# Hybrid decoder layer on one core: GpSimd without splits, and the last tile's routing ahead of the other tiles' gather

## The chip, the cores and the metric

One core of a Trainium2 chip (trn2) runs one kernel launch. The metric is the device time of a launch in microseconds (us); several runs of each kernel are given, and one further execution was recorded by the hardware profiler. Engines are named as in the profile: PE is TensorE (PEld its weight loads), DVE is VectorE, ACT is ScalarE, POOL is GpSimd, and SP issues most of the DMAs.

## The reference

One decoder layer over 512 tokens of width 1024, all in float32:

```python
x = x + mixer(rmsnorm(x, norm1_g))          # three mixers, merged by gates, then @ w_o
h = rmsnorm(x, norm2_g)
g_p, g_idx = top_k(softmax(h @ w_grp + b_grp), 1)       # one of 4 expert groups
e_val, e_idx = top_k((h @ w_exp + b_exp)[group g_idx], 2)   # two of its 4 experts
gate = softmax(e_val) * g_p
for e in range(16):
    out += gate[:, e] * ((silu(h @ w1[e]) * (h @ w3[e])) @ w2[e])
result = rmsnorm(x + out, final_g)
```

w1 and w3 are 1024x512 for each expert and w2 is 512x1024. Each token goes to two experts of 16.

## The kernel before

**Precision.** Every large product is made of three matmuls (`three`, L1423 to L1427): a float32 operand is split into a hi half (a copy that is rounded) and a lo half (the rest), and hi*hi, hi*lo and lo*hi are added in PSUM. The hi half of a weight is made by ScalarE (`hi_sub`, L561), the lo half by VectorE (`lo_sub`, L902), in pieces of 128x1024 called subs here; each has one of 4 slots. The semaphores `hi_made`, `lo_made` and `sub_used` count subs in order. Raw weights come by SP in chunks of two subs into a ring of 6, and a chunk of the ring is loaded anew when `lo_made` says that its subs are split.

**Stages.** The mixer is a list of jobs (L52) up to `w_o`, whose second half is done tile by tile (a tile is 128 of the 512 tokens, L1514 to L1542). Behind each tile, `x_mid(t)` adds the residual (DVE, L1129), `turn_mid(t)` transposes the rows (PE, L1459), `copy_x_t(t)` brings them to SBUF (ACT, L752) and `route(t)` multiplies them by the router's weights (PE, L1468); `square_of`, `root_of`, `inverse_root` and `h2_of` normalise the tile, `h2_hi` and `h2_lo` split it, and `store_h2` writes it to DRAM (POOL queue, L470).

**Choice and ranks.** `logits_of(t)` scales the logits (L1145). For tiles 0 to 2 together, `choose_group` and `choose_expert` (L1154 to L1170) are a row of small VectorE ops, each of which waits for the one before (`link`, L895); tile 3 has its own `choose` (L1174 to L1192). `ranks_of` (L1478) counts, by matmuls with a triangular matrix, the place that each token has in its expert's list. `slots_of` (L1198 to L1203) turns the ranks of the first two experts into one-hots.

**The first experts.** The rows of experts 0 and 1 are not fetched by a DMA; they are gathered by matmuls of h2 with the one-hots: `gather` (L1588, tiles 0 to 2, in two halves of the width) and `gather_late` (L1599, tile 3, in four quarters). Each quarter is split by `sel_hi` (ACT, L788) and `sel_lo` (DVE, L1252), and quarter q with sub q of w1 is one step of the first w1 product (`w1_of`, L1667, with `by_quarters`). w3 follows with subs 4 to 7, then `hid_of` (L1263) forms the hidden block and `turn_hid` (L1625) transposes it. From there the loop over the experts runs (`body`).

**The order around the change** is written by hand, one list for each engine; an engine does its list in order, and whatever stands behind a wait waits too. GpSimd makes the lo halves of subs 1, 2 and 3 of w1 (`first_lo`, L472 to L477), between its stores of h2; VectorE passes them on by raising `lo_made` behind `sel_lo(1)` to `sel_lo(3)` (L1274). VectorE makes sub 0 (`moe_lo(i0, 0, c0, 0)`, L1233), 4 to 7 and the rest. The lists of tokens of the other experts come from `list_tokens` (L1608), a product of `rank_hot` (L1277) and `token_of`, and land in `table` (L1284), by which GpSimd then fetches the rows of experts 2 and up (`load_block`, L494). ScalarE does the two exps of the gates' softmax (L782, L783) ahead of `sel_hi`; their inputs are made by VectorE (`soft_in`, L1242) ahead of `sel_lo`.

TensorE's list between the w_o product and the loop:

```python
ranks_of(range(TT - 1), 0, False)
turn_mid(3)
gather(0, range(1))
route(3)
gather(0, range(1, TT - 1))
gather(1, range(TT - 1))
ranks_of(late, 1, True)
for q in range(4):
    gather_late(q)
w1_of(0, False, i0, 0, first=True)
list_tokens()
w3_of(0, False, i0, 0, 4, first=True)
```

Of the kernel before, what the change touches and what calls it, by code (L numbers as in the profile page):

```python
# [89 lines left out]
def trunk(nc, x, norm1_g, w_in, conv_a_w, w_a_out, conv_b_w, conv_b_b, lru_wa, lru_ba, lru_wx,  # L90
# [24 lines left out]
    with ExitStack() as ctx:  # L115
# [26 lines left out]
        inv_cnt = sb("inv_cnt", [P, 4, 16])  # L142
# [18 lines left out]
        rank_of = sb("rank_of", [P, 2, TT])  # L161
# [3 lines left out]
        xtra_n = sb("xtra_n", [1, 8])  # L165
# [4 lines left out]
        rows = sg[0:NROWS, 0, 0:P]  # L170
        xtra = sg[0:1, 0, P:2 * P].rearrange("p (a e) -> p a e", e=NE)
# [239 lines left out]
        def _(pool):  # L411
# [17 lines left out]
                           allow_small_or_imprecise_dtypes=True).then_inc(s("iotas"), 1)  # L429
            nc.gpsimd.iota(token_no[:, :], pattern=[[P, TT]], base=-SEQ, channel_multiplier=1,  # L430
# [41 lines left out]
            def first_lo(k):  # L472

                pool.wait_ge(hi_made, MIX_SUBS + k + 1)
                c, slot = MIX_CHUNKS + k // 2, (MIX_SUBS + k) % SUB_SLOTS
                nc.gpsimd.tensor_tensor(w_lo[:, slot, :, :], raw[:, c % RAW_SLOTS, 2 * (k % 2):2 * (k % 2) + 2, :],
                                        w_hi[:, slot, :, :], SUB).then_inc(s("pool_lo"), 1)  # L477

            for t in range(TT - 1):
                store_h2(t)  # L480
            first_lo(1)
            first_lo(2)
            store_h2(TT - 1)
            first_lo(3)
# [72 lines left out]
        def _(act):  # L557
# [332 lines left out]
        def _(dve):  # L890
# [62 lines left out]
            dve.wait_ge(s("iotas"), 9)  # L953
# [21 lines left out]
            V.memset(cnt[:, 3, :], 1.0)  # L975
# [186 lines left out]
            def choose_expert(ts, k):  # L1162
                if k:
                    link(V.scalar_tensor_tensor(out=rt[:, 8, ts, :], in0=rt[:, 10, ts, :], scalar=-3.0 * BIG, in1=rt[:, 8, ts, :],
                                                op0=MUL, op1=ADD))
                link(V.tensor_reduce(r1[:, 2 + k, ts], rt[:, 8, ts, :], AX_X, ALU.max))
                link(V.tensor_tensor(rt[:, 9, ts, :], rt[:, 8, ts, :], wide(r1[:, 2 + k, :], ts, NE), ALU.is_equal))
                link(V.tensor_tensor(rt[:, 9, ts, :], rt[:, 9, ts, :], e_no[:, ts, :], MUL))
                link(V.tensor_reduce(r1[:, 4, ts], rt[:, 9, ts, :], AX_X, ALU.min))
                link(V.tensor_tensor(rt[:, 10 + k, ts, :], e_no[:, ts, :], wide(r1[:, 4, :], ts, NE), ALU.is_equal))  # L1170
# [23 lines left out]
            def slots_of(ts, rows):  # L1194
# [23 lines left out]
            h2_of(1)  # L1218
            x_mid(2)
            h2_lo(1)  # L1220
# [19 lines left out]
            V.tensor_tensor(rt[:, 13, :, 0:NG], lg, wide(r1[:, 0, :], all_t, NG), SUB).then_inc(s("soft_base"), 1)  # L1240
            dve.wait_ge(s("soft_base"), 1)
            V.tensor_tensor(r1[:, 5, :], r1[:, 3, :], r1[:, 2, :], SUB).then_inc(s("soft_in"), 1)  # L1242
# [34 lines left out]
            V.tensor_tensor(rank_hot[:, :, :, :].rearrange("p k t s -> p (k t) s"),  # L1277
                            slot_iota[:, :].unsqueeze(1).to_broadcast([P, 2 * TT, P]),
                            rank_of[:, :, :].rearrange("p k t -> p (k t)").unsqueeze(2).to_broadcast([P, 2 * TT, P]),
                            ALU.is_equal).then_inc(s("rank_hot"), 1)  # L1280
# [12 lines left out]
            def blocks_of_extras():  # L1293

                link(V.tensor_scalar(cnt[:, 1, :], count, float(P), None, ALU.is_gt))
                for k in (2, 3):
                    link(V.scalar_tensor_tensor(out=cnt[:, 1, :], in0=count, scalar=float(k * P), in1=cnt[:, 1, :],
                                                op0=ALU.is_gt, op1=ADD))
                link(V.tensor_tensor_scan(cnt[:, 2, :], cnt[:, 3, :], cnt[:, 1, :], 0.0, MUL, ADD))
                link(V.tensor_tensor(cnt[:, 5, :], cnt[:, 2, :], cnt[:, 1, :], SUB))  # L1300

            def positions():
                V.tensor_tensor(rt[:, 5, :, :], rc[:, 3, :, :], rank, ADD)
                link(V.scalar_tensor_tensor(out=cnt[:, 5, :], in0=cnt[:, 5, :], scalar=float(P), in1=cnt[:, 0, :], op0=MUL, op1=ADD))
                link(V.scalar_tensor_tensor(out=rt[:, 4, :, :], in0=rank, scalar=float(P),
                                            in1=cnt[:, 5, :].unsqueeze(1).to_broadcast([P, TT, NE]), op0=ALU.is_ge, op1=MUL))
# [113 lines left out]
        def _(pe):  # L1420
# [66 lines left out]
            for j, (kind, arg, n) in enumerate(JOBS):  # L1487
# [26 lines left out]
                if kind == "w_o" and arg == 1:  # L1514
# [253 lines left out]
```

## Time and profile before

| what | value |
|---|---|
| runs (us) | 807.24, 808.91, 808.90 |
| median | 808.9 |
| profiled execution, its own time | 807.41 |
| its span, first to last instruction | 805.7 |
| mean granted TensorE clock | 0.98 |
| PE busy | 764.7 us (95% of the span) |
| DVE busy | 573.5 us (71%) |
| ACT busy | 451.8 us (56%) |
| POOL busy | 57.5 us (7%) |

The profiled execution takes 807.41 us, of which 805.7 lie between its first and its last instruction. Times in the rows further down are us from the start of that span. A busy PE is one that has matmuls under way; how fast these are depends on the granted clock, of which 1.00 is 2.4 GHz and 0.50 is 1.2 GHz. The w_o product ends at about 473, the loop over the experts begins at about 508, and what the change touches lies between the two, but for some buffers and constants.

### The profile page before, as it was taken

Reading aid. Unit: us, or ns where it says so; the run is one execution under the profiler, and the core shown is the slowest. Engines: PE = TensorE matmul, PEld = TensorE weight load, DVE = VectorE, ACT = ScalarE, POOL = GpSimd, SP = SyncE. Lnnn points to the kernel's source line nnn. Section 1 sums busy time; section 2 is a strip of 40 time slices with the busy share of each in tenths; the row PEclk is TensorE's granted clock in tenths of the full one; section 3 lists DMA queues with packets and bytes.
Section 4 is the critical chain, followed back from the end, with each engine's and each line's share of the span. In section 5 each row is a group of like instructions: output and inputs, shape, how many; then the busy total and the mean of one; then the engine's idle time right before and its main releaser. Section 6 shows DMA issues by size and latency. Waiting matters only on the chain.

```text
span 805.7 us, 9827 instructions
## 1 busy us (share of the span) xinstructions
PE 764.7 (95%) x3532; PEld 637.3 (79%) x3532; DVE 573.5 (71%) x694; ACT 451.8 (56%) x539; POOL 57.5 (7%) x75
## 2 busy tenths in 40 slices
PE   4999999999999999999999979999999999999980
PEld 4888888888888888888888868788888888888860
DVE  5617475235479747398255577899999999999985
ACT  6421334223455344657232544888888888888852
POOL 1100100000000000000001021101101111110021
PEclk9999999999999999999999988999999999999995
DMA  9723724233331332413237203999999999999955
GB/s 345 236 66 105 272 69 157 78 105 105 104 105 53 110 110 69 156 52 116 95 104 258 109 27 140 339 400 407 391 406 396 412 394 406 383 404 390 371 184 208
DMA packets 53410, 173.96 MB, mean 216 GB/s; under 512 B 4245, under 2 KB 6949, under 8 KB 46144
## 3 DMA queue, kind: packets, MB, share of 16 engines
q1 hardware_dynamic: 46192, 148.65, 49.7%
q0 software_dynamic: 7008, 24.81, 8.4%
q8 instruction: 22, 0.36, 0.2%
q14 instruction: 12, 0.10, 0.0%
q10 hardware_dynamic: 176, 0.05, 0.0%
HBM read 164.51 MB, written 16.27 MB: 224 GB/s over the span
## 4 chain that ended last, share of the span: by engine, by line
PE 94%; DVE 2%; DMA 2%; issue 1%; ACT 0%; ACTq 0%; POOL 0%; POOLq 0%; DVEq 0%
PE ps L1425 29%; PE ps L1427 29%; PE ps L1426 29%; PE ps L1617 2%; PE ps L1588 1%; PE ps L1468 1%; PE ps L1625 1%; DMA raw<-expert_rows,pos_i 1%; DMA sg<-in_norm_g_dram 1%; PE ps L1459 1%; PE ps L1431 1%; DVE m L1404 0%; DMA expert_rows<-td 0%; ACTq L290 0%; DVE sg L1170 0%
## 5 line engine op out<-in xcount | busy, mean ns | idle before, releaser
L902 DVE TENSOR_TENSOR w_lo<-raw,w_hi 128x1024 fp32r<-128x1024 f32 (+1 forms) x272 | 324.4, 1220 | 178.1 <-ACT w_hi L561 171.8
L561 ACT ACTIVATE w_hi<-raw 128x1024 fp32r<-128x1024 f32 (+1 forms) x275 | 288.3, 1059 | 228.0 <-PE ps L1427 225.3
L1425 PE MATMUL ps<-w_hi,h_hi 128*128 128x512 f32 x448 | 177.7, 397 | 0.3 <-DVE h_lo L1267 0.3
L1425 PE MATMUL ps<-h_hi,w_hi 128*128 128x512 f32 x448 | 174.5, 389 | 1.0 <-DVE h_lo L949 1.0
L1427 PE MATMUL ps<-w_hi,h_lo 128*128 128x512 f32 x448 | 174.8, 390 | 0.0
L1426 PE MATMUL ps<-w_lo,h_hi 128*128 128x512 f32 x448 | 174.5, 389 | 0.0
L1426 PE MATMUL ps<-h_lo,w_hi 128*128 128x512 f32 x448 | 174.3, 389 | 0.0
L1427 PE MATMUL ps<-h_hi,w_lo 128*128 128x512 f32 x448 | 174.3, 389 | 0.0
L1425 PEld LDWEIGHTS ps<-h_hi,w_hi 128*128 128x128 f32 x448 | 84.1, 188 | 18.9 <-issue 1.2
L1427 PEld LDWEIGHTS ps<-w_hi,h_lo 128*128 128x128 f32 x448 | 84.1, 188 | 17.8
L1427 PEld LDWEIGHTS ps<-h_hi,w_lo 128*128 128x128 f32 x448 | 84.1, 188 | 17.6
L1425 PEld LDWEIGHTS ps<-w_hi,h_hi 128*128 128x128 f32 x448 | 84.2, 188 | 17.3 <-DVE h_lo L1267 0.7
L1426 PEld LDWEIGHTS ps<-h_lo,w_hi 128*128 128x128 f32 x448 | 84.1, 188 | 17.2
L1426 PEld LDWEIGHTS ps<-w_lo,h_hi 128*128 128x128 f32 x448 | 84.3, 188 | 16.5
L1425 PE MATMUL ps<-y_hi,w_hi 128*128 128x512 f32 x148 | 57.6, 390 | 0.0
L1427 PE MATMUL ps<-y_hi,w_lo 128*128 128x512 f32 x148 | 57.6, 389 | 0.0
L1426 PE MATMUL ps<-y_lo,w_hi 128*128 128x512 f32 x148 | 57.6, 389 | 0.0
L1425 PEld LDWEIGHTS ps<-y_hi,w_hi 128*128 128x128 f32 x148 | 27.8, 188 | 6.1 <-issue 0.4
L1427 PEld LDWEIGHTS ps<-y_hi,w_lo 128*128 128x128 f32 x148 | 27.8, 188 | 5.8
L1426 PEld LDWEIGHTS ps<-y_lo,w_hi 128*128 128x128 f32 x148 | 27.8, 188 | 5.7
L1096 DVE RECIPROCAL ta<-ta 128x512 f32<-128x512 f32 x8 | 26.8, 3353 | 0.3
L494 POOL DMA_INDIRECT td<-h_rows,table x14 | 20.4, 1461 | 79.4 <-PE ps L1617 57.4
(253 smaller groups left out, 569.9 us busy)
## 6 DMA issues: line engine op xcount, KB each, us to landing
raw<-in_moe_w_dram SPq DMA_DIRECT2D x96, 1024.0 KB, 7.5
raw<-in_w_in_dram SPq DMA_DIRECT2D x28, 1024.0 KB, 5.2
expert_rows<-tc POOLq DMA_DIRECT2D x15, 512.0 KB, 8.4
raw<-in_w_b_out_dram SPq DMA_DIRECT2D x4, 1024.0 KB, 5.0
raw<-in_w_o_dram SPq DMA_DIRECT2D x4, 1024.0 KB, 5.0
m<-in_x_dram SPq DMA_DIRECT2D x4, 512.0 KB, 4.9
raw<-in_w_a_out_dram SPq DMA_DIRECT2D x2, 1024.0 KB, 6.5
raw<-in_w_c_out_dram SPq DMA_DIRECT2D x2, 1024.0 KB, 5.1
```

The costliest lines, as they stand in the source:

```text
L494: nc.gpsimd.indirect_dma_start(out=block_rows[b % 2], out_offset=None, in_=h2_dram[:, :], in_offset=bass.IndirectOffsetOnAxis(ap=token_at, ...
L561: nc.scalar.activation(w_hi[:, dst_slot, 0:cols_n, :], src, ACT.Copy).then_inc(hi_made, 1)
L902: V.tensor_tensor(w_lo[:, slot, 0:n, :], src, w_hi[:, slot, 0:n, :], SUB).then_inc(lo_made, 1)
L1096: link(V.reciprocal(ta[:, q, :], ta[:, q, :]))
L1425: T.matmul(o, a_hi, b_hi, start=start, stop=False)
L1426: T.matmul(o, a_hi, b_lo, start=False, stop=False)
L1427: return T.matmul(o, a_lo, b_hi, start=False, stop=stop)
L1431: return T.transpose(ps[:, k, t * P:(t + 1) * P], m_rows[:, t, k * P:(k + 1) * P], ident[:, :])
L1459: ins = T.transpose(ps[:, bank(JOB["w_o0"], 2 * (t % 2) + k // 4), (k % 4) * P:(k % 4 + 1) * P], m_rows[:, t, k * P:(k + 1) * P], ident[:, :])
L1468: ins = T.matmul(ps[:, bank(JOB["w_o1"], t), 0:20], x_t[t % 2][:, k, :], w_r[:, k, :], start=(k == 0), stop=(k == KD - 1))
L1588: ins = T.matmul(half_bank(h)[:, k, :], rows[:, t, c], one_hot[:, t, :], start=(t == 0 and not lo and k % 2 == 0), stop=False, skip_group_ ...
L1617: ins = T.transpose(block_bank(h)[:, k, :], kth(block_rows[h], k), ident[:, :])
```

## The change

- GpSimd no longer makes lo halves; VectorE makes subs 1 to 3, one behind each of the first three `sel_lo`, and sub 0 ahead of the logits of tile 2.
- On VectorE, `x_mid(3)` moves from behind the early choice to a place inside the choice of the second expert: `choose_expert` is cut in two, and the last two steps (`take_first`) and the sum `routed16` come behind `x_mid(3)`. `x_mid(2)` and `h2_lo(1)` change places.
- On TensorE, `turn_mid(3)` goes ahead of the early ranks, `route(3)` ahead of all gathers, and the late ranks ahead of the last tile of the second half's gather. The list of tokens goes between the second and the third quarter of w1.
- `rank_of`, and a new iota that it is compared with, are fp16 (`rank_hot` and `token_of` were so already); `rank_hot` is made ahead of `sel_lo`.
- The inputs of the gates' exps are made behind the last `sel_lo`, and ScalarE's exps come behind the four `sel_hi`.
- `inv_cnt` and `xtra_n` share space with other tiles; rows of `cnt` are renumbered.

```diff
@@ buffers @@
-        rank_of = sb("rank_of", [P, 2, TT])
+        rank_of = sb("rank_of", [P, 2, TT], F16)
+        iota16 = sb("iota16", [P, P], F16)
...
+        inv_cnt = cnt[:, 1:5, :]
+        xtra_n = sg[0:1, 0, 2 * P:2 * P + 8]
@@ GpSimd @@
+            nc.gpsimd.iota(iota16[:, :], pattern=[[1, P]], base=0, channel_multiplier=0,
+                           allow_small_or_imprecise_dtypes=True).then_inc(s("iotas"), 1)
...
-            for t in range(TT - 1):
+            for t in range(TT):
                 store_h2(t)
-            first_lo(1)
-            first_lo(2)
-            store_h2(TT - 1)
-            first_lo(3)
@@ ScalarE @@
-            act.wait_ge(s("soft_in"), 1)
-            nc.scalar.activation(rt[:, 14, :, 0:NG], rt[:, 13, :, 0:NG], ACT.Exp).then_inc(s("soft_exp"), 1)
-            nc.scalar.activation(r1[:, 6, :], r1[:, 5, :], ACT.Exp).then_inc(s("soft_exp"), 1)
...
             for q in range(4):
                 sel_hi(q)
+            act.wait_ge(s("soft_in"), 1)
+            nc.scalar.activation(rt[:, 14, :, 0:NG], rt[:, 13, :, 0:NG], ACT.Exp).then_inc(s("soft_exp"), 1)
+            nc.scalar.activation(r1[:, 6, :], r1[:, 5, :], ACT.Exp).then_inc(s("soft_exp"), 1)
             for k in range(4, 8):
                 moe_hi(i0, 0, c0, k)
@@ VectorE @@
+            h2_lo(1)
             x_mid(2)
-            h2_lo(1)
             logits_of(0)
...
             logits_of(1)
+            moe_lo(i0, 0, c0, 0)
             logits_of(2)
             choose_group(early)
             choose_expert(early, 0)
+            take_first(early, 0)
             choose_expert(early, 1)
+
+            x_mid(3)
+            take_first(early, 1)
             V.tensor_tensor(routed16[:, early, :], rt[:, 10, early, :], rt[:, 11, early, :], ADD).then_inc(s("routed"), 1)
-            x_mid(3)
             slots_of(early, slice(0, (TT - 1) * NE))
-            moe_lo(i0, 0, c0, 0)
             inverse_root(3)
...
-            link(V.tensor_reduce(rank_of[:, :, :], rt[:, 0:2, :, :], AX_X, ADD))
+            link(V.tensor_reduce(rank_of[:, :, :], rt[:, 0:2, :, :], AX_X, ALU.max))
...
+            V.tensor_tensor(rank_hot[:, :, :, :].rearrange("p k t s -> p (k t) s"),
+                            iota16[:, :].unsqueeze(1).to_broadcast([P, 2 * TT, P]),
+                            rank_of[:, :, :].rearrange("p k t -> p (k t)").unsqueeze(2).to_broadcast([P, 2 * TT, P]),
+                            ALU.is_equal).then_inc(s("rank_hot"), 1)
...
             for q in range(4):
                 sel_lo(q)
-                if q:
-                    dve.wait_ge(s("pool_lo"), q)
-                    dve.sem_inc(lo_made, 1)
+                if q < 3:
+                    moe_lo(i0, 0, c0, q + 1)
+            V.tensor_tensor(rt[:, 13, :, 0:NG], lg, wide(r1[:, 0, :], all_t, NG), SUB).then_inc(s("soft_base"), 1)
+            dve.wait_ge(s("soft_base"), 1)
+            V.tensor_tensor(r1[:, 5, :], r1[:, 3, :], r1[:, 2, :], SUB).then_inc(s("soft_in"), 1)
             moe_lo(i0, 0, c0, 4)
-            moe_lo(i0, 0, c0, 5)
             dve.wait_ge(s("listed"), 1)
             V.tensor_scalar(table[:, 0:NE], ps[:, 3, 0:NE], float(SEQ), None, ADD).then_inc(s("table_in"), 1)
-            for k in range(6, 8):
+            for k in range(5, 8):
                 moe_lo(i0, 0, c0, k)
@@ TensorE @@
+                    turn_mid(3)
                     ranks_of(range(TT - 1), 0, False)
-                    turn_mid(3)
...
                     ins.then_inc(sub_used, 1)
+                    if by_quarters and i == 1:
+                        list_tokens()
...
-            gather(0, range(1))
             route(3)
-            gather(0, range(1, TT - 1))
-            gather(1, range(TT - 1))
+            gather(0, range(TT - 1))
+            gather(1, range(TT - 2))
             ranks_of(late, 1, True)
+            gather(1, range(TT - 2, TT - 1))
             for q in range(4):
                 gather_late(q)
             w1_of(0, False, i0, 0, first=True)
-            list_tokens()
             w3_of(0, False, i0, 0, 4, first=True)
```

## Rows read from the trace of the kernel before

**Rows 1.** TensorE in order of time: start, duration (us), operation; idle before and releaser.

```profile
477.71 0.20 PE L1478 MATMUL ps<-routed,ltri 128*128 128x16 f16 x1 [4.75 <-DVE routed L1230]
...
493.72 0.39 PE L1599 MATMUL ps<-h_hi,y_hi 128*128 128x256 f32 x1 [1.14 <-DVE h_hi L1203]
493.94 0.28 PE L1599 MATMUL ps<-h_hi,y_lo 128*128 128x256 f32 x1
494.06 0.28 PE L1599 MATMUL ps<-h_hi,y_hi 128*128 128x256 f32 x1
...
508.14 0.66 PE L1625 MATMUL ps<-ident,tb 128*128 128x128 f32 x4 [0.79 <-DVE tb L1263]
```

**Rows 2.** Busy time by windows of 1 us; PEclk, the granted clock, third from the end.

```profile
476.00:477.00 1.00, 0.00 (x0) 0.00 (x0) 0.86 (x5) 0.00 (x0) 0.15 (x1) 0.80 0.00 0
...
490.00:491.00 1.00, 1.00 (x9) 1.00 (x9) 0.53 (x1) 0.00 (x0) 0.00 (x0) 0.87 0.00 0
```

**Rows 3.** VectorE in order of time, the early choice.

```profile
468.86 0.24 DVE L1145 SCALAR_TENSOR_TENSOR sg<-ps,stat,b_r 128x20 f32<-128x20 f32 x1 [1.63 <-PE ps L1468]
...
471.62 2.31 DVE L1170 TENSOR_TENSOR sg<-rc,r 128x48 f32<-128x48 f32 x1
473.96 2.25 DVE L1164 SCALAR_TENSOR_TENSOR sg<-sg 128x48 f32<-128x48 f32 x1
...
477.21 0.21 DVE L1170 TENSOR_TENSOR sg<-rc,r 128x48 f32<-128x48 f32 x1
...
477.58 0.68 DVE L1129 TENSOR_TENSOR m<-m,ps 128x512 f32<-128x512 f32 x1
```

**Rows 4.** GpSimd in order of time, its splits.

```profile
471.48 4.67 POOL L476 TENSOR_TENSOR w_lo<-raw,w_hi 128x1024 fp32r<-128x1024 f32 x2 [5.92 <-ACT w_hi L561]
...
483.94 2.37 POOL L476 TENSOR_TENSOR w_lo<-raw,w_hi 128x1024 fp32r<-128x1024 f32 x1
```

**Rows 5.** The chain that ended last, in order of time: start, duration (us), what.

```profile
460.36 0.87 PE ps L1459 x8
...
463.85 1.70 PE ps L1468 x16
...
481.99 3.23 PE ps L1468 x16
```

**Rows 6.** ScalarE in order of time.

```profile
467.12 1.06 ACT L561 ACTIVATE w_hi<-raw 128x1024 fp32r<-128x1024 f32 x1 [0.39 <-PE ps L1427]
...
478.29 1.06 ACT L739 ACTIVATE ta<-m 128x1024 f32<-128x1024 f32 x1 [5.53 <-DVE m L1129]
...
480.32 1.02 ACT L752 ACTIVATE tc<-ps 128x1024 f32<-128x1024 f32 x1 [0.87 <-PE ps L1459]
...
501.71 1.06 ACT L561 ACTIVATE w_hi<-raw 128x1024 fp32r<-128x1024 f32 x1 [0.29 <-PE ps L1427]
...
504.58 3.93 ACT L561 ACTIVATE w_hi<-raw 128x1024 fp32r<-128x1024 f32 x4
```

**Rows 7.** VectorE in order of time, from the last tile's logits on.

```profile
485.26 0.24 DVE L1145 SCALAR_TENSOR_TENSOR sg<-ps,stat,b_r 128x20 f32<-128x20 f32 x1 [2.22 <-PE ps L1468]
...
485.72 0.62 DVE L1175 SCALAR_TENSOR_TENSOR sg<-sg,r,rc 128x4 f32<-128x4 f32 x1
...
488.89 0.24 DVE L1190 SCALAR_TENSOR_TENSOR routed<-rc,r,sg 128x16 f16<-128x16 f32 x1
...
494.50 0.29 DVE L1247 TENSOR_TENSOR token_of<-sg,token_no 128x128 f16<-128x128 f32 x1
...
495.13 2.48 DVE L1252 TENSOR_TENSOR h_lo<-ps,h_hi 128x512 fp32r<-128x512 f32 x4 [0.33 <-ACT h_hi L788]
...
497.53 1.22 DVE L1277 TENSOR_TENSOR rank_hot<-slot_iota,rank_of 128x1024 f16<-128x1024 f32 x1
...
512.01 4.70 DVE L902 TENSOR_TENSOR w_lo<-raw,w_hi 128x1024 fp32r<-128x1024 f32 x4
```

**Rows 8.** Whom ScalarE waited for, 510 to 770 us: total, times, longest.

```profile
ACT w_hi L561 <- PE ps L1427: 37.6, 131, 0.8
```

More of the change, by code:

```diff
@@ L141, in trunk @@
         c8 = sb("c8", [P, 10, KD])
-        inv_cnt = sb("inv_cnt", [P, 4, 16])
         stat = sb("stat", [P, 8, TT])
@@ L164, in trunk @@
         eps_col = sb("eps_col", [P, 1])
-        xtra_n = sb("xtra_n", [1, 8])
         xtra_i = sb("xtra_i", [1, 9], I32)
@@ L470, in store_h2 @@
                 pool.dma_start(h2_dram[t * P:(t + 1) * P, :], h2_nat[t]).then_inc(s("h2_stored"), 16)
[L472 to L477, printed above, removed]
-            for t in range(TT - 1):
+            for t in range(TT):
                 store_h2(t)
-            first_lo(1)
-            first_lo(2)
-            store_h2(TT - 1)
-            first_lo(3)
             pool.wait_ge(s("h2_stored"), 16 * TT)
@@ L951, in _ @@
             split_next()
-            dve.wait_ge(s("iotas"), 9)
+            dve.wait_ge(s("iotas"), 10)
             for g, w in enumerate(WINDOWS):
@@ L973, in _ @@
             V.tensor_scalar(c8[:, 9, :], c8[:, 6, :], -8.0, None, MUL).then_inc(s("c8_made"), 1)
-            V.memset(cnt[:, 3, :], 1.0)
+            V.memset(cnt[:, 5, :], 1.0)
             dve.wait_ge(s("router_in"), 64)
@@ L1168, in choose_expert, with take_first @@
                 link(V.tensor_tensor(rt[:, 9, ts, :], rt[:, 9, ts, :], e_no[:, ts, :], MUL))
+            def take_first(ts, k):
                 link(V.tensor_reduce(r1[:, 4, ts], rt[:, 9, ts, :], AX_X, ALU.min))
@@ L1239, in _ @@
             slots_of(late, slice((TT - 1) * NE, (TT + 1) * NE))
-            V.tensor_tensor(rt[:, 13, :, 0:NG], lg, wide(r1[:, 0, :], all_t, NG), SUB).then_inc(s("soft_base"), 1)
-            dve.wait_ge(s("soft_base"), 1)
-            V.tensor_tensor(r1[:, 5, :], r1[:, 3, :], r1[:, 2, :], SUB).then_inc(s("soft_in"), 1)
             link(V.tensor_tensor(rt[:, 0:2, :, :], rt[:, 10:12, :, :], rank.unsqueeze(1).to_broadcast([P, 2, TT, NE]), MUL))
-            link(V.tensor_reduce(rank_of[:, :, :], rt[:, 0:2, :, :], AX_X, ADD))
+            link(V.tensor_reduce(rank_of[:, :, :], rt[:, 0:2, :, :], AX_X, ALU.max))
             V.tensor_tensor(token_of[:, :, :, :], rt[:, 10:12, :, :],
                             token_no[:, :].unsqueeze(1).unsqueeze(3).to_broadcast([P, 2, TT, NE]), MUL).then_inc(s("token_of"), 1)
+            V.tensor_tensor(rank_hot[:, :, :, :].rearrange("p k t s -> p (k t) s"),
+                            iota16[:, :].unsqueeze(1).to_broadcast([P, 2 * TT, P]),
+                            rank_of[:, :, :].rearrange("p k t -> p (k t)").unsqueeze(2).to_broadcast([P, 2 * TT, P]),
+                            ALU.is_equal).then_inc(s("rank_hot"), 1)
             def sel_lo(q):
@@ L1271, in _ @@
                 sel_lo(q)
-                if q:
-                    dve.wait_ge(s("pool_lo"), q)
-                    dve.sem_inc(lo_made, 1)
+                if q < 3:
[3 more added lines that the diff above has]
+            V.tensor_tensor(r1[:, 5, :], r1[:, 3, :], r1[:, 2, :], SUB).then_inc(s("soft_in"), 1)
             c1, i1 = MIX_CHUNKS + 4, MIX_SUBS + 8
[L1277 to L1280, printed above, removed]
             moe_lo(i0, 0, c0, 4)
-            moe_lo(i0, 0, c0, 5)
             dve.wait_ge(s("listed"), 1)
             V.tensor_scalar(table[:, 0:NE], ps[:, 3, 0:NE], float(SEQ), None, ADD).then_inc(s("table_in"), 1)
-            for k in range(6, 8):
+            for k in range(5, 8):
                 moe_lo(i0, 0, c0, k)
@@ L1298, in blocks_of_extras @@
                                                 op0=ALU.is_gt, op1=ADD))
-                link(V.tensor_tensor_scan(cnt[:, 2, :], cnt[:, 3, :], cnt[:, 1, :], 0.0, MUL, ADD))
-                link(V.tensor_tensor(cnt[:, 5, :], cnt[:, 2, :], cnt[:, 1, :], SUB))
+                link(V.tensor_tensor_scan(cnt[:, 2, :], cnt[:, 5, :], cnt[:, 1, :], 0.0, MUL, ADD))
+                link(V.tensor_tensor(cnt[:, 3, :], cnt[:, 2, :], cnt[:, 1, :], SUB))
             def positions():
                 V.tensor_tensor(rt[:, 5, :, :], rc[:, 3, :, :], rank, ADD)
-                link(V.scalar_tensor_tensor(out=cnt[:, 5, :], in0=cnt[:, 5, :], scalar=float(P), in1=cnt[:, 0, :], op0=MUL, op1=ADD))
+                link(V.scalar_tensor_tensor(out=cnt[:, 3, :], in0=cnt[:, 3, :], scalar=float(P), in1=cnt[:, 0, :], op0=MUL, op1=ADD))
                 link(V.scalar_tensor_tensor(out=rt[:, 4, :, :], in0=rank, scalar=float(P),
-                                            in1=cnt[:, 5, :].unsqueeze(1).to_broadcast([P, TT, NE]), op0=ALU.is_ge, op1=MUL))
+                                            in1=cnt[:, 3, :].unsqueeze(1).to_broadcast([P, TT, NE]), op0=ALU.is_ge, op1=MUL))
                 link(V.tensor_tensor(rt[:, 4, :, :], rt[:, 4, :, :], rt[:, 5, :, :], ADD))
```

## The prediction

> **What bounds the kernel now.** I read the page first, then TensorE's waits, then the chain that ended last around them, then VectorE, GpSimd and ScalarE in order of time over the same 45 us. The page shows a kernel bound by TensorE, 95% busy. So what can be won is where TensorE stands still or runs at its lower clock, and nearly all of that lies between the end of the w_o product and the first expert. [rows 1] shows three stops there: 4.75 us before the ranks of tiles 0 to 2, 1.14 us before the late gather (tile 3's), 0.79 us before the turn of the first hidden block at 508.14. The first stop costs a second time: the granted clock falls at 476.6 (0.80 in that us) and returns at 490.3 [rows 2]. In between it is 0.50, 1.2 GHz, and TensorE's turn, route and gathers all lie there; route(3) takes 3.23 us, where route(1) took 1.70 at full clock [rows 5].
>
> The first stop has one cause in the rows. VectorE chooses the experts of tiles 0 to 2 in steps of a quarter us, but the one-hot of the first expert takes 2.31 us and the masking after it 2.25 [rows 3]; the same one-hot for the second expert takes 0.21. They end where GpSimd's two splits of w1 end (471.48 and 4.67 us for both), and a third op that should take 0.2 takes 0.62 and ends with GpSimd's third split, at 486.3 [rows 4, 7]. x_mid(3), which releases tile 3's turn, stands behind the choice at 477.58 on VectorE's queue.
>
> **The change up to the late gather.** Times are of the old trace's axis.
> - The split of quarter 0 moves ahead of the last logits. Its hi half ends at 467.12 + 1.06 = 468.18 [rows 6], a split takes 1.17 in a row of four (4.70) [rows 7], so these logits start at 469.4 instead of 468.86: 0.5 us lost.
> - Without GpSimd's splits: 2.76 us on to the first one-hot (471.62 - 468.86) [rows 3], then 0.24 for it, 0.24 for the masking, three more steps at 0.25. x_mid(3), now ahead of the second expert's last steps, starts at 473.4 instead of 477.58.
> - The turn starts 0.7 later as now, at 474.1; TensorE has stood since 477.71 - 4.75 = 472.96, so 1.1 us. 8 transposes at full clock are 0.87 [rows 5]: 475.0. ScalarE's square starts 0.7 after x_mid(3) as well (478.29 - 477.58) and takes 1.06, so its copy starts at 475.2 or a little later and ends at 476.3 (1.02) [rows 6]. TensorE has the early ranks (0.2) and then nothing, since route(3) now stands ahead of all gathers: a new stop of 1.1 us. route(3): 476.3 to 478.0.
> - VectorE's own work from x_mid(3) to these logits ended, before, at 485.26 - 2.22 = 483.04, 5.45 after x_mid(3); less the split that moved, plus the three steps put behind x_mid(3) (0.7), it is ready by 478.4 at the latest. I take 478.2 for the logits.
> - The choice of tile 3: 488.89 - 485.26 = 3.63, less 0.42 for the op that GpSimd held, then two last steps (0.25 each) and the lo half of h2 (1.17): 483.1. TensorE meanwhile does 40 gather matmuls at 0.12 [rows 1] and the late ranks (0.2): 483.0. The two meet. Then the 1.14 of slots as now (with 8 gathers beneath): the late gather starts at 484.2 instead of 493.72: **9.5 us won**.
>
> **From the late gather to the first hidden block** (14.42 now, 493.72 to 508.14). Here the change adds work, as VectorE takes over three splits and the one-hots.
> - Three small ops of 0.29 [rows 7], then rank_hot, now ahead of w1: VectorE gets to the first selected quarter at 486.2. ScalarE would have had it by 484.2 + 1.41 = 485.6, so 0.6 is lost. rank_hot is not in the trace with 16-bit sources. Its bounds are 1.22, its time now, and half of that, about 0.6, if narrower data doubles the rate; I take 1.22, the only row of this shape. The Trainium skill's "Vector Engine (DVE) Microarchitecture Reference", section 5.1, speaks against the fp16 too: pairs of 16-bit elements are packed only where every operand steps by one, and a single element read again and again ran at the single rate; the rank of each token is read so. By that rule rank_hot stays at 1.22, and without it the sum is 0.6 lower; no row here shows either.
> - Quarter q of w1 needs a selection's lo (2.48 / 4 = 0.62) and a split (1.17): 1.79 per quarter, while TensorE needs about 1.4 (8 of them and the late gather took 13.63). VectorE is the bound: quarters start at 486.9, 488.7, 490.5 and 492.3, the last ends at 493.7. The list of tokens (0.2) is hidden in a gap.
> - **The new wait**: ScalarE's two exps now stand ahead of hi(4) and need VectorE's last two small ops, which stand behind the last selection. That is at 492.6, the exps end by 492.9 (some 0.3, an estimate from the small ops), hi(4) (1.06) at 493.95, lo(4) at 495.2. Queued behind the exps are hi(4) to hi(7), and w3 waits for them: TensorE stands 1.55 us.
> - w3: 4 at 1.4, to 500.85 (splits come every 1.17). hi(7) at 492.9 + 3 x 0.98, hi(8) 2.87 later as now (504.58 - 501.71) [rows 6], its lo until 501.0, then the product: the turn of the hidden block starts at about 501.7, against 508.14.
>
> So 17.5 us in place of 14.4: **3.1 us given back**, 6.4 left. Costed at nothing: the extra iota at the start (VectorE needs it some 20 us later), the buffers that share space, GpSimd's store of h2's tile 3 (no longer behind splits; its readers come after the token table), and the table, written behind lo(4), which starts w3 too, as now. In the expert loop ScalarE's splits waited for TensorE's matmuls in 131 cases, 37.6 us, and for no transfer [rows 8], so the loop moves as a whole. The profiled execution took 807.41 (span 805.7): 807.4 - 6.4 = **801.0**. It lies near the lowest of the runs, 1.5 below their median of 808.9.
>
> **Rivals.**
> - **The clock falls all the same.** The two new stops have only 0.87 of transposes and 0.2 of ranks between them, 472.96 to 476.3. For: the old fall came after 3.6 us of standing. Against: neither stop is longer than the 1.14 us at 492.6, which left it at full clock, and 460.36 to 465.5, transposes and 20-column matmuls alone, ran at full speed [rows 1, 5]. Price: route 3.23; if the clock returns 5.1 us after gathers run back to back, as now, 21 gathers at 0.24 (twice 0.12) and 19 at 0.12; late gather at 488.1, 3.9 lost: **804.9**. If it stays low through the gathers, 490.3: 807.1. The Trainium skill's "TensorE: Matmul & The Clock Gate", Part 4, would have this one: transposes don't count as activity there, so by it 804.9 to 807.1. The rows from 460 speak against it, though routing matmuls stand between the transposes there.
> - **The loop is held by transfers after all.** Then the end moves with the release of expert 1's weights, the last by lo(7): now not before 504.0 (hi(7) ends at 502.8), then 498.7: 5.3 earlier, **802.1**. Against: [rows 8].
> - **Slower: VectorE as the bound, with nothing to pay for it.** The 3.1 us between late gather and hidden block is sure; it is paid for only if the late gather starts before 493.7 - 3.1 = 490.6. That decides. If the two 2.3 us ops stay long without GpSimd's splits, x_mid(3) starts at 477.5, TensorE stands 5 us, the clock falls, turn and copy end at 481.3, route(3) at 484.5, gathers at 491.9, late gather at 493.3: 2.7 slower, **810.1**. For: no row shows these ops with GpSimd idle at that place. Against: all three long ops end with a GpSimd split, and the same op took 0.21 later.
>
> **Chances.** Forecast 0.64, clock 0.22, transfers 0.06, slower 0.06, something that cancels all 0.02. Only the clock's far end and part of the transfers' case come within 0.2% of before (1.6 us, about what a measurement of this kernel can tell from no change): faster 0.88, same 0.06, slower 0.06. Range: below, 0.6 for rank_hot at half, 1.0 if the slots or the wait for the exps come out that much shorter, 0.2 as the lowest run lies 0.2 under the profiled one: 799.2. Above, half a us past the clock's likelier price: 805.4; this also holds a forecast that spreads up by 1.5, as the runs shown do, and leaves out the slower case, the clock's far end and little else.
>
> **What would show it.** Right: both ops near 0.24; x_mid(3) near 473.4; clock 1.00 from 470 to 500; late gather near 484; quarters of w1 about 1.8 apart; a stop of some 1.5 us ahead of w3, released through ScalarE's exps; rank_hot at 1.2. Wrong: clock 0.50 under the gathers, TensorE waiting in the expert loop, or a late gather after 490.6.

## The result, and the profile after

The changed kernel takes 805.23 us (median of 6 runs, 804.84 to 806.14); beside it the kernel before took 807.73 (6 runs, 807.12 to 808.91). The ratio is 0.9968, 95% interval 0.9955 to 0.998: faster by 2.5 us, where 6.4 were forecast. The profiled execution took 805.07 (span 803.2), 2.34 less than that of before.

Where the 2.34 come from, by four landmarks on TensorE of the two profiled executions:

| from, to | before | after | difference |
|---|---|---|---|
| start to the first three-term matmul | 15.43 | 17.36 | +1.93 |
| from there to the turn of tile 0 | 438.43 | 438.35 | -0.08 |
| turn of tile 0 to the turn of the first hidden block ("the stretch") | 54.28 | 49.32 | -4.96 |
| from there to the end of the span | 297.56 | 298.17 | +0.61 |
| outside the span | 1.71 | 1.87 | +0.16 |

So the stretch that the change works on won 5.0, not 6.4 (to 47.9), and 2.6 were lost in the other rows, where the change does next to nothing. The turn of tile 0 starts at 455.71 (before: 453.86), so times of after stand 1.85 behind the forecast's axis.

VectorE in order of time, the choice: both long ops are gone [rows 3].

```profile
474.05 0.21 DVE L1164 TENSOR_TENSOR sg<-rc,r 128x48 f32<-128x48 f32 x1
474.29 0.21 DVE L1156 SCALAR_TENSOR_TENSOR sg<-sg 128x48 f32<-128x48 f32 x1
...
475.26 0.69 DVE L1121 TENSOR_TENSOR m<-m,ps 128x512 f32<-128x512 f32 x1
```

The last tile's rows (L1121) start at 475.26, 473.4 on the forecast's axis. TensorE behind them, in order of time:

```profile
476.00 1.09 PE L1452 MATMUL ps<-ident,m 128*128 128x128 f32 x8 [1.14 <-DVE m L1121]
...
478.20 2.01 PE L1461 MATMUL ps<-w_r,tc 128*128 128x20 f32 x16 [0.98 <-ACT tc L745]
480.05 1.20 PE L1581 MATMUL ps<-h_hi,y_hi 128*128 128x256 f32 x4
481.05 1.05 PE L1581 MATMUL ps<-h_hi,y_lo 128*128 128x256 f32 x4
...
484.00 0.64 PE L1581 MATMUL ps<-h_hi,y_lo 128*128 128x256 f32 x4
...
487.89 0.39 PE L1592 MATMUL ps<-h_hi,y_hi 128*128 128x256 f32 x1
...
505.03 0.66 PE L1618 MATMUL ps<-ident,tb 128*128 128x128 f32 x4 [0.78 <-DVE tb L1260]
```

The stop of 4.75 us [rows 1] has become two, 1.14 ahead of the turn and 0.98 ahead of route(3), as forecast. But the gathers start at 1.05 for four matmuls and only later take 0.64. Busy time by windows of 1 us (PEclk is third from the end):

```profile
479.00:480.00 1.00, 1.00 (x11) 1.00 (x11) 1.00 (x1) 0.28 (x1) 0.00 (x0) 0.99 0.06 16
480.00:481.00 1.00, 1.00 (x6) 1.00 (x6) 0.90 (x5) 0.70 (x1) 0.44 (x1) 0.50 0.00 0
...
483.00:484.00 1.00, 1.00 (x9) 1.00 (x9) 0.88 (x5) 0.00 (x0) 0.00 (x0) 0.80 0.00 0
```

The granted clock fell at 480.0 and was back at 483.4: 3.4 us at 0.50, where it had been 13.7 before [rows 2]. It fell while TensorE was busy, 1.8 us after the last stop. The late gather started at 487.89, 1.8 later than forecast (484.2 + 1.85).

Behind it VectorE, ScalarE and TensorE, in order of time:

```profile
488.60 1.22 DVE L1242 TENSOR_TENSOR rank_hot<-iota,rank_of 128x1024 f16<-128x1024 f16 x1
489.74 0.69 DVE L1249 TENSOR_TENSOR h_lo<-ps,h_hi 128x512 fp32r<-128x512 f32 x1
490.34 1.22 DVE L894 TENSOR_TENSOR w_lo<-raw,w_hi 128x1024 fp32r<-128x1024 f32 x1
491.47 0.69 DVE L1249 TENSOR_TENSOR h_lo<-ps,h_hi 128x512 fp32r<-128x512 f32 x1
```

```profile
495.94 0.22 ACT L804 ACTIVATE sg<-sg 128x16 f32<-128x16 f32 x1 [5.20 <-DVE r L1273]
496.06 0.19 ACT L805 ACTIVATE r<-r 128x4 f32<-128x4 f32 x1
496.15 3.89 ACT L554 ACTIVATE w_hi<-raw 128x1024 fp32r<-128x1024 f32 x4
```

```profile
498.51 0.51 PE L1418 MATMUL ps<-w_hi,h_hi 128*128 128x512 f32 x1 [1.17 <-DVE w_lo L894]
```

rank_hot takes 1.22 from 16-bit sources, as it did from 32-bit ones [rows 7]; the quarters come 1.73 apart; w3 waits 1.17, through the exps and hi(4). From the late gather to the hidden block it is 17.14 us (14.42 before; 17.5 forecast).

### The profile page after: what moved, and what is told of

Read it like the earlier page. It is cut to its first block, busy times and chain, and to the rows that moved or that the text cites. A ratio compares the mean times of both kernels' runs of the same rounds, so it can differ in the third digit from the quotient of the medians.

```text
span 803.2 us, 9826 instructions
## 1 busy us (share of the span) xinstructions
PE 763.1 (95%) x3532; PEld 634.5 (79%) x3532; DVE 572.2 (71%) x697; ACT 451.2 (56%) x539; POOL 51.8 (6%) x73
## 4 chain that ended last, share of the span: by engine, by line
PE 93%; DVE 3%; DMA 2%; ACT 1%; issue 1%; ACTq 0%; POOL 0%; POOLq 0%; DVEq 0%
PE ps L1418 29%; PE ps L1420 29%; PE ps L1419 29%; PE ps L1610 2%; PE ps L1618 1%; PE ps L1581 1%; DVE w_lo L894 1%; DMA sg<-in_norm_g_dram 1%; PE ps L1461 1%; PE ps L1424 1%; DMA raw<-expert_rows,pos_i 1%; DVE m L1397 0%; DMA expert_rows<-td 0%; PE ps L1452 0%; ACTq L292 0%
## 5 line engine op out<-in xcount | busy, mean ns | idle before, releaser
L894 DVE TENSOR_TENSOR w_lo<-raw,w_hi 128x1024 fp32r<-128x1024 f32 (+1 forms) x275 | 327.8, 1219 | 181.6 <-ACT w_hi L554 175.3
L1420 PEld LDWEIGHTS ps<-h_hi,w_lo 128*128 128x128 f32 x448 | 84.1, 188 | 17.5
```

Source lines behind the costliest of these rows:

```text
L894: V.tensor_tensor(w_lo[:, slot, 0:n, :], src, w_hi[:, slot, 0:n, :], SUB).then_inc(lo_made, 1)
L1420: return T.matmul(o, a_lo, b_hi, start=False, stop=stop)
```

## The experiments

All times are us. "To late" is from the turn of tile 0 to the late gather, "to hidden" from there to the turn of the hidden block, both in the profiled execution; "half" is the time at a granted clock of 0.50 within them, and a run "loses the clock" when it falls to that there. "Clock" is the mean granted clock of each run, lowest and highest. It is a coarse sign: at the end of every profile, where TensorE has no work left, the clock is at 0.50 for another 18 to 23 us, and a mean of 0.986 stood in one profile for no loss in the stretch (TensorE kept busy) and in another for 3.4 us (the changed kernel).

| kernel | median (range, runs) | ratio to before, interval | to late | to hidden | half | clock |
|---|---|---|---|---|---|---|
| changed | 805.23 (804.84 to 806.14, 6) | 0.9968, 0.9955 to 0.998 | 32.18 | 17.14 | 3.4 | 0.982 to 0.986 |
| before, splits given away | 801.73 (800.93 to 801.97, 5) | 0.9914, 0.9901 to 0.9926 | 30.99 | 16.13 | 0 | 0.987 |
| changed, TensorE kept busy | 802.91 (801.46 to 809.21, 12) | 0.994, 0.9918 to 0.9962 | 30.68 | 17.12 | 0 | 0.979 to 0.988 |
| changed, exps behind | 803.78 (803.21 to 804.06, 5) | 0.9942, 0.9929 to 0.9954 | 33.70 | 15.72 | 6.8 | 0.983 to 0.984 |
| changed, splits back | 808.17 (807.04 to 809.74, 11) | 1.0001, 0.9992 to 1.001 | 39.67 | 14.85 | 13.7 | 0.977 to 0.982 |
| changed, gather first | 807.03 (804.8 to 808.38, 11) | 0.9981, 0.9972 to 0.999 | 35.82 | 17.18 | 10.2 | 0.981 to 0.988 |
| gather first, three mended | 805.89 (804.67 to 806.17, 5) | 0.9963, 0.9951 to 0.9976 | 34.48 | 15.29 | 6.8 | 0.980 to 0.984 |
| changed, order back | 802.72 (802.12 to 805.56, 5) | 0.9929, 0.9916 to 0.9942 | 35.18 | 17.14 | 10.2 | 0.981 to 0.989 |
| order back, three mended | 801.11 (800.58 to 803.73, 5) | 0.9917, 0.9904 to 0.993 | 31.22 | 15.30 | 0 | 0.980 to 0.988 |
| changed, ranks first | 806.02 (805.11 to 806.5, 6) | 0.9968, 0.9957 to 0.998 | 34.38 | 17.14 | 6.8 | 0.984 to 0.985 |
| before, splits away, lows early | 801.22 (800.56 to 805.55, 6) | 0.9919, 0.9901 to 0.9937 | 34.65 | 15.17 | 6.8 | 0.982 to 0.987 |

### GpSimd's splits alone, both ways

The kernel before with only the splits given to VectorE (a1), and the changed kernel with them given back (a4):

```diff
-            first_lo(1)
-            first_lo(2)
...
-            first_lo(3)
...
-                if q:
-                    dve.wait_ge(s("pool_lo"), q)
-                    dve.sem_inc(lo_made, 1)
+                if q < 3:
+                    moe_lo(i0, 0, c0, q + 1)
```

The edit of a4 is the same backwards.

> The kernel before, with only GpSimd's three splits given to VectorE (one behind each of the first three sel_lo); every other list stays as it was. If GpSimd's splits are what held the two 2.3 us ops: both near 0.24, x_mid(3) some 4 us earlier, the stop of 4.75 us under 1 us, the clock 1.00 from 470 to 500, and the stretch from the turn of tile 0 to the turn of the first hidden block 46 to 48 us in place of 54.1; 800 to 802 in all, so below the changed kernel. If the gain comes from the new order of the lists: the ops or the stop stay, and the time is within 1 us of before.

> The changed kernel with GpSimd's three splits back, all other lists as changed. If these splits are what held VectorE: two or more of the small ops of the early choice take 2 us again, TensorE stands 4 to 5 us ahead of tile 3's turn, the clock falls, 808 to 811. If the new order alone protects the choice from them: no op over 0.7 and 804 to 806.

VectorE of the second, in order of time, and its GpSimd:

```profile
471.76 2.27 DVE L1171 TENSOR_TENSOR sg<-sg,rc 128x48 f32<-128x48 f32 x1
474.06 0.20 DVE L1174 TENSOR_REDUCE r<-sg 128x3 f32<-128x48 f32 x1
474.30 2.02 DVE L1175 TENSOR_TENSOR sg<-rc,r 128x48 f32<-128x48 f32 x1
```

```profile
471.54 4.72 POOL L480 TENSOR_TENSOR w_lo<-raw,w_hi 128x1024 fp32r<-128x1024 f32 x2 [5.91 <-ACT w_hi L565]
```

With the splits the long ops are back, and whole kernel and stretch (54.52) stand where they stood before; without them, in the old order, the stretch takes 47.12 and the time is 801.73. The two ops are long because GpSimd splits beside them, and giving these three splits away is worth all of the gain and more: by the ratios the rest of the change costs 0.9968 - 0.9914 = 0.0054, 4.4 us (each ratio is good to some 0.0013, so the difference to about 1.5 us). TensorE around the turn without the splits, in the old order: three short stops, and gathers at 0.64 behind them.

```profile
475.00 0.18 PE L1472 MATMUL ps<-routed,ltri 128*128 128x16 f16 x1 [0.58 <-DVE routed L1226]
...
475.59 1.09 PE L1453 MATMUL ps<-ident,m 128*128 128x128 f32 x8 [0.29 <-DVE m L1125]
477.11 0.74 PE L1582 MATMUL ps<-h_hi,y_hi 128*128 128x256 f32 x4 [0.43 <-DVE h_hi L1199]
477.69 0.64 PE L1582 MATMUL ps<-h_hi,y_lo 128*128 128x256 f32 x4
```

The Trainium skill's "SBUF — State Buffer", section "SBUF: two separate sides", has the mechanism: VectorE and GpSimd share a pair of ports that one instruction holds for all its length, and an op of VectorE with two sources in SBUF needs it too. The rows agree: the two long ops have two sources, and the one-source op between them, beside the same splits, took 0.20.

### The clock: TensorE kept busy in the second stop

Five 512-column matmuls behind the early ranks, into a free bank; their product is not used.

```diff
                     ranks_of(range(TT - 1), 0, False)
+                    pe.wait_ge(s("h2_hi"), 1)
+                    for _ in range(5):
+                        T.matmul(ps[:, 2, :], y_hi[:, 0, 0:P], y_hi[:, 1, :], start=True, stop=True)
```

> The changed kernel with five spare 512-column matmuls between the early ranks and route(3), where TensorE stood 0.98 us. If too little work on TensorE between 474.9 and 480 let the clock fall: clock 1.00 throughout, gathers at 0.12, the late gather and all behind it 1.5 us earlier, 803.7. If the clock falls for another reason, or the fall costs nothing, as VectorE's choice of tile 3 ends last anyway: clock 0.50 for some 3.4 us as before, or the same time, 805.2.

TensorE in order of time:

```profile
475.60 1.09 PE L1452 MATMUL ps<-ident,m 128*128 128x128 f32 x8 [1.14 <-DVE m L1121]
...
476.68 1.39 PE L1537 MATMUL ps<-y_hi 128*128 128x512 f32 x5
477.90 1.86 PE L1461 MATMUL ps<-w_r,tc 128*128 128x20 f32 x16
479.62 0.72 PE L1584 MATMUL ps<-h_hi,y_hi 128*128 128x256 f32 x4
480.18 0.64 PE L1584 MATMUL ps<-h_hi,y_lo 128*128 128x256 f32 x4
```

The matmuls fill the stop and delay route(3) by 0.1; the gathers run at 0.64 to 0.72 from the start, and the stretch takes 47.80, where 47.9 was forecast for the change. So the clock is what the forecast of the stretch lacked. Why it falls this run doesn't show, as the spare matmuls both end the stop and put 512-column work between the transposes and the 20-column matmuls. The cure isn't certain: three of the twelve runs took 807.68 to 809.21 with a mean clock of 0.979 or 0.980; the profile is of another one.

### The exps

```diff
-            act.wait_ge(s("soft_in"), 1)
-            nc.scalar.activation(rt[:, 14, :, 0:NG], rt[:, 13, :, 0:NG], ACT.Exp).then_inc(s("soft_exp"), 1)
-            nc.scalar.activation(r1[:, 6, :], r1[:, 5, :], ACT.Exp).then_inc(s("soft_exp"), 1)
             for k in range(4, 8):
                 moe_hi(i0, 0, c0, k)
+            act.wait_ge(s("soft_in"), 1)
+            nc.scalar.activation(rt[:, 14, :, 0:NG], rt[:, 13, :, 0:NG], ACT.Exp).then_inc(s("soft_exp"), 1)
+            nc.scalar.activation(r1[:, 6, :], r1[:, 5, :], ACT.Exp).then_inc(s("soft_exp"), 1)
```

> The changed kernel with ScalarE's two exps behind the hi halves 4 to 7 instead of ahead of them. If the wait for the exps is what holds w3: the stop of 1.17 us ahead of w3 goes, hi(4) ends before the last sel_lo, the first hidden block 1.3 us earlier, 803.9. If VectorE's queue holds w3 anyway (split 4 behind the last sel_lo): the stop stays near 1 us, 805.2.

From the late gather to the hidden block it is 15.72 in place of 17.14, and w3 no longer waits: the new wait costs 1.4. The edit lies behind the late gather, so it can't have touched the clock, yet here that was at 0.50 for 6.8 us instead of 3.4. That was the first sign that the time lost to the clock differs from one execution to the next.

### Again: is the late start the change's?

Both kernels once more as they are (b3, b4).

> The changed kernel once more, for a second profile of it. The first three-term matmul of its profile starts at 17.36 us where the kernel before has 15.43, and 1.9 us of the gain is lost there. If that is chance (when the rows of the norm land, and how long the first transposes run at half the clock), it starts anywhere from 15 to 17.5 here and the stretch from the first turn to the first hidden block is again 49 to 51; the time then moves by as much. If it belongs to the changed kernel, it starts at 16.8 to 17.4 again.

> The kernel before once more, for a second profile of it. If the early start of its profile (first three-term matmul at 15.43 us) is chance, it starts at 15 to 17.5 here and the time is up to 2 us above the first profile's 807.4; if it comes with GpSimd's splits in the program, as in the run that puts them back (15.48), it starts at 15.4 again.

TensorE's first instructions in the profile of before, in that of before again, and in that of the changed kernel, three views:

```profile
9.12 0.39 PE L1435 MATMUL ps<-ident,sg 96*128 96x96 f32 x1 [9.12 <-DMA sg<-in_norm_g_dram]
9.31 5.16 PE L1431 MATMUL ps<-ident,m 128*128 128x128 f32 x32
15.43 0.47 PE L1425 MATMUL ps<-h_hi,w_hi 128*128 128x512 f32 x1 [0.96 <-DVE h_lo L949]
```

```profile
9.42 6.51 PE L1431 MATMUL ps<-ident,m 128*128 128x128 f32 x32
16.68 0.47 PE L1425 MATMUL ps<-h_hi,w_hi 128*128 128x512 f32 x1 [0.75 <-DVE h_lo L949]
```

```profile
9.91 0.39 PE L1428 MATMUL ps<-ident,sg 96*128 96x96 f32 x1 [9.91 <-DMA sg<-in_norm_g_dram]
10.09 6.43 PE L1424 MATMUL ps<-ident,m 128*128 128x128 f32 x32
17.36 0.47 PE L1418 MATMUL ps<-h_hi,w_hi 128*128 128x512 f32 x1 [0.83 <-DVE h_lo L941]
```

The late start is chance: the same kernel before started at 15.43 and at 16.68, the changed one at 17.36 and 16.31, and the other profiles lie between 15.48 and 17.65. It depends on when the norm's rows land (9.1 to 9.9 here) and on how long the 32 transposes behind them take (5.16 to 6.51). The second pair took 811.31 and 804.9, with stretches of 56.75 and 50.91; TensorE was at 0.50 for 17 us of 450 to 500 in the one and for 6.8 in the other. The 17 us of the kernel before begin far ahead of its long stop. TensorE and two windows of that second profile:

```profile
461.43 1.03 PE L1459 MATMUL ps<-ident,m 128*128 128x128 f32 x8
462.30 1.86 PE L1468 MATMUL ps<-w_r,tc 128*128 128x20 f32 x16
464.00 1.07 PE L1459 MATMUL ps<-ident,m 128*128 128x128 f32 x8
464.91 2.62 PE L1468 MATMUL ps<-w_r,tc 128*128 128x20 f32 x16
```

```profile
465.00:466.00 1.00, 1.00 (x11) 1.00 (x9) 0.95 (x1) 0.01 (x1) 0.00 (x0) 0.90 0.00 0
466.00:467.00 1.00, 1.00 (x7) 1.00 (x6) 0.00 (x0) 1.00 (x2) 0.53 (x1) 0.50 0.00 0
```

The clock fell at 465.8 for 10.2 us, with TensorE busy throughout and no stop ahead of it: since 461.43 it had done nothing but transposes and 20-column matmuls. In the thirteen other profiles of this study the same work ran at 1.00. So a stop isn't needed for a fall, and what one profile shows of the clock needn't come again in the next. The profiled execution of the changed kernel was lucky in its clock (3.4) and unlucky at its start and its end (0.8 longer than in the second profile).

### Which part of the new order loses the clock

Tile 0's gather ahead of route(3) again (b1); early ranks and their input ahead of the turn again, route(3) as changed (c3); both (c1).

```diff
@@ b1 and c1, TensorE @@
+            gather(0, range(1))
             route(3)
-            gather(0, range(TT - 1))
+            gather(0, range(1, TT - 1))
@@ c3 and c1, VectorE @@
-            x_mid(3)
             take_first(early, 1)
             V.tensor_tensor(routed16[:, early, :], rt[:, 10, early, :], rt[:, 11, early, :], ADD).then_inc(s("routed"), 1)
+            x_mid(3)
@@ c3 and c1, TensorE @@
-                    turn_mid(3)
                     ranks_of(range(TT - 1), 0, False)
+                    turn_mid(3)
```

> The changed kernel with one line of TensorE's order put back: the gather of tile 0's first half runs ahead of route(3) again, as in the kernel before, instead of behind it. Theory: the clock falls at 480 because the two stops of 1.14 and 0.98 us now lie on both sides of route(3) with only transposes, ranks and 20-column matmuls between them; a gather of 256 columns (1.1 us) in the second stop takes it away. Then the granted clock is 1.00 from 470 to the late gather, the stretch from the first turn to the first hidden block takes 47.8 us (49.3 in the changed kernel) and the time is 802.5 to 803.5. Rival 1: the stops do it in whichever order; the clock falls as in the changed kernel, time 805. Rival 2: the clock holds, but route(3) comes 1.0 us later and with it the last tile's logits and the late gather: stretch 48.8, time 804.

> Half of that order put back: the early ranks' input ahead of the last tile's rows and the early ranks ahead of the turn, but route(3) still ahead of all gathers. Theory: the stop that counts is the one in which VectorE makes the ranks' input and the slots; with the turn over it the clock holds: 48, time 802.7. Rival: route(3) with its 20-column matmuls ahead of the gathers is enough to lose the clock: 49 to 51, 805.

> The changed kernel with the order of the last tile's rows, turn and route put back as it was before (VectorE: the early ranks' input ahead of the last tile's rows; TensorE: early ranks ahead of the turn, tile 0's gather ahead of route(3)); GpSimd still splits nothing and the list is as the change has it. Theory: the new order is what lets the clock fall, as the turn's 0.9 us no longer covers VectorE's making of the slots, so that TensorE stands still longer around the turn; with the order back the clock holds from 470 on, as in the kernel in which only GpSimd's splits are given away. Then the first turn to the late gather takes 31.0 us (that kernel) and the late gather to the first hidden block 17.1 (the changed kernel): 48.1, time 802.7. Rival: the clock falls for the list's sake or by chance: 49 to 53, 805 or more.

TensorE in order of time, gather first, then ranks first, then the order back:

```profile
474.39 1.09 PE L1452 MATMUL ps<-ident,m 128*128 128x128 f32 x8 [1.16 <-DVE m L1121]
...
477.32 1.23 PE L1581 MATMUL ps<-h_hi,y_hi 128*128 128x256 f32 x4 [1.70 <-DVE h_hi L1197]
```

```profile
474.88 0.18 PE L1470 MATMUL ps<-routed,ltri 128*128 128x16 f16 x1 [1.20 <-DVE routed L1227]
...
475.47 1.09 PE L1451 MATMUL ps<-ident,m 128*128 128x128 f32 x8 [0.29 <-DVE m L1121]
477.68 3.34 PE L1460 MATMUL ps<-w_r,tc 128*128 128x20 f32 x16 [1.11 <-ACT tc L745]
```

```profile
474.45 0.18 PE L1470 MATMUL ps<-routed,ltri 128*128 128x16 f16 x1 [1.16 <-DVE routed L1227]
...
475.04 1.09 PE L1451 MATMUL ps<-ident,m 128*128 128x128 f32 x8 [0.29 <-DVE m L1121]
476.56 1.02 PE L1580 MATMUL ps<-h_hi,y_hi 128*128 128x256 f32 x4 [0.42 <-DVE h_hi L1197]
```

The theory of the gather-first run fell: the gather alone has to wait for the slots (1.70), and in its profile the clock falls sooner and for longer. Ranks first alone loses it too; the stop ahead of route(3) is still there (1.11). With both back, four of five runs had a mean clock of 0.988 or 0.989 and took 802.12 to 803.46, as expected; the profiled one lost it (0.981, 805.56). The standing time around the turn, added up from the rows of each profile, goes with this: 1.30 with the splits alone given away (0.58, 0.29 and 0.43; all five runs at 0.987), 1.87 with the order back, 2.12 in the changed kernel (0.982 to 0.986, and both profiles show the fall), 2.60 with ranks first (at most 0.985), 2.86 with the gather first (ten of eleven at 0.981). The kernel kept busy stood for 1.14 and lost it in three runs of twelve, and the second profile of the kernel before shows a fall with no stop ahead of it, so standing time alone isn't the rule. What lies between the turn and route(3) changes with it: the kernels that kept the clock in most runs have a gather or the spare matmuls there, the changed kernel and ranks first have neither, and gather first has one and lost the clock all the same. What counts beside the standing time these runs don't separate. By the ratios the new order costs 0.9968 - 0.9929 = 0.0039, 3.1 us (again to about 1.5).

### The costs mended together

The exps behind hi(4) to hi(7), and the low half of w1's second sub-block ahead of tile 3's root, once with the gather first (b2), once with the order back (c2); and that low half in the kernel before without GpSimd's splits (c4).

```diff
             slots_of(early, slice(0, (TT - 1) * NE))
+            moe_lo(i0, 0, c0, 1)
             inverse_root(3)
...
-                if q < 3:
-                    moe_lo(i0, 0, c0, q + 1)
+                if q < 2:
+                    moe_lo(i0, 0, c0, q + 2)
```

> The kernel of the run before with two more edits: the two exps of the softmax behind the highs 4 to 7 on ScalarE, and the low half of w1's second sub-block made ahead of the last tile's root on VectorE, in the time in which that engine waits, so that it leaves the row of the quarters. If the three costs are separate (clock 1.5, exps 1.4, one step of 1.1 in the quarters), the stretch from the first turn to the first hidden block takes 47.8 - 1.4 - 1.1 = 45.3 us and the time is 800 to 801, below the 801.7 of the kernel in which only GpSimd's splits are given away. Rival: w1's quarters are then held by ScalarE's highs of the gathered half (about 0.5 each) and the low half on TensorE's clock, so that the third edit gives nothing: 46.4, 801.5. Rival: the clock falls all the same: 47.5 or more, 802 to 803.

> The kernel of the run before with the exps behind the highs 4 to 7 and the low half of w1's second sub-block ahead of the last tile's root. If the clock holds and the costs are separate: 31.0 from the first turn to the late gather, 17.1 - 1.4 - 1.1 = 14.6 from there to the first hidden block, 45.6 in all, time 800.2, the lowest of the study. Rival: the clock falls, 47.5 or more, 802 or more. Rival: the third edit gives nothing, as another engine holds w1's quarters: 46.7, 801.3.

> The kernel before with GpSimd's splits given to VectorE, and the low halves of w1's first two sub-blocks made where VectorE waits (ahead of the third logits, and ahead of the last tile's root); the list, the exps and the order of the rows stay as before. Against the kernel with the splits alone given away (801.7) it shows the third edit by itself: one step of the quarters less, 16.1 - 1.1 = 15.0 from the late gather to the first hidden block, 46.0 in all, time 800.6. Against the run with the order back and the three edits it shows what the list's new place is worth with the exps out of the way: 0.4 us by the sum above. Rival: the earlier low half gives nothing, 47.1 and 801.7.

b2 lost its clock and can't be told from the changed kernel (45.3 and 800 to 801 expected, stretch 49.77). c2 kept it in its profile: stretch 46.52 (45.6 expected), 801.11. From the late gather to the hidden block c2 takes 15.30 and c4 15.17, so with the exps out of the way the list's new place is worth nothing, where I had expected 0.4. The earlier low half gives 1.0 in the old list (16.13 to 15.17) and 0.4 in the new one (15.72 to 15.30). Both moved the early low half of sub-block 0 ahead of the third logits, as the change does; that makes the first stop 1.14 to 1.16 instead of 0.58, and one of five and two of six runs lost the clock. Their medians can't be told from the 801.73 of the kernel with nothing but the splits given away: that one is the simplest kernel here that beats both the kernel before and the changed one.

## Why the prediction was right and where it failed

- **What bounds, and the cause of the stop: right.** GpSimd's splits made the two long ops; without them they take 0.21 each (0.24 forecast), and putting them back restores 808.17.
- **The order of events up to route(3): right.** On the forecast's axis the last tile's rows start at 473.4 (473.4 forecast), the turn at 474.15 (474.1), route(3) at 476.35 (476.3), tile 3's logits (VectorE, 480.25) at 478.4 (478.2). Both stops are there, at 1.14 and 0.98 (1.1 each).
- **"40 gathers at 0.12" at a clock of 1.00: the step that failed.** The clock fell 1.8 us behind the second stop. Sixteen gathers took 3.5 instead of 1.9, they started 0.2 late behind a slower route(3), and the late gather came 1.8 late; in the second profile, with 6.8 us at half clock, the stretch took 1.6 more still. With the clock held by spare matmuls the stretch is 47.80 against the 47.9 of the sum (the late gather 0.3 later than forecast, what follows 0.4 shorter). That the clock fell is shown; why it falls in one execution for 3.4 us, in another for 6.8 and in some not at all stays open.
- **The rival "the clock falls all the same" happened.** Its 804.9 stands beside 805.07 and 804.9 of the two profiled executions. For the first that is luck: the late gather came 1.8 late, not 3.9, and start and end made up the difference; in the second it came 3.4 late. I gave it 0.22, on two rows: no stop longer than 1.14, and transposes with 20-column matmuls that ran at full speed from 460 on. The first holds, but in the second profile of the kernel before the clock fell with no stop at all. The second holds in thirteen of the fourteen profiles and fails in that one, where the same transposes and 20-column matmuls lost the clock at 465.8. So neither row could rule the fall out. The Trainium skill's "TensorE: Matmul & The Clock Gate", Part 4, had spoken for this rival, and both falls agree; whether the transposes are the reason no run here shows, as none replaced them and 20-column matmuls stood beside them each time.
- **From late gather to hidden block: right in kind and size.** 17.14 against 17.5. Quarters 1.73 apart (1.79), w3's wait for the exps 1.17 at TensorE and 1.4 in the run without it (1.55). rank_hot stays at 1.22 in fp16, the end of the bounds that I took; the Trainium skill's "Vector Engine (DVE) Microarchitecture Reference", section 5.1, by which a rank read again and again keeps the single rate, agrees.
- **The loop.** TensorE waits in it once, 0.2 us for VectorE; no transfer took its place.
- **The sum against the profiled execution.** Of the 4.1 us between 801.0 and 805.07, 1.4 are the stretch and 2.6 start, end and what lies outside the span; the repeats show the start as chance (and the end varies too, 298.17 and 297.34 in the two profiles of the changed kernel). The median's gain is as small by another mix: four of the six runs had a mean clock of 0.982 or 0.984 against the profiled one's 0.986, which points to more time lost to the clock. How much of each lies in them no trace shows.

## What to carry to other kernels

Take an engine off a shared resource before reordering the others around it: the splits alone were worth 6.8 us, and of the rest of the change, which gave back some 4, the new order is about 3. Where TensorE's clock is at stake, look at the whole stretch of stops, transposes and short matmuls and not at its longest stop, and don't take the clock of one profile for that of the next: run and profile a kernel more than once. Something moved behind late work for space on one queue (the exps) needs a look at what stands behind it there.

## What the runs showed of the hardware that was not expected

- The clock fell behind stops of 1.14 and 0.98 us, while TensorE was busy, and the same kernel lost it for 3.4 us in one execution and for 6.8 in another. The kernel before lost it for 13.7 and for 17, and in the second case first with no stop at all, under transposes and 20-column matmuls (465.8).
- At the start the pace of the 32 transposes goes from 6 or 7 in a us to 11, while TensorE does nothing else and the granted clock stands at 1.00 throughout; what sets the slower pace these profiles don't show. Windows of 1 us of the kernel before with its splits given away:

```profile
12.00:13.00 1.00, 1.00 (x6) 1.00 (x5) 0.00 (x0) 0.97 (x1) 0.00 (x0) 1.00 1.06 391
13.00:14.00 1.00, 1.00 (x7) 1.00 (x6) 0.88 (x1) 0.09 (x1) 0.00 (x0) 1.00 1.06 391
14.00:15.00 1.00, 1.00 (x11) 1.00 (x10) 0.35 (x1) 0.00 (x0) 0.00 (x0) 1.00 1.05 387
```
